# The last pair of feed-forward columns: three plain tiles summed and normed ahead of the last four half products, gates and splits by thirds

### What does this kernel compute?

```python
def conv_ffn(x, prev, w_up, conv_w, conv_b, w_down):
    a, b = jnp.split(x @ w_up, 2, axis=-1)          # D_FF = 2816 columns each
    a_full = jnp.concatenate([prev, a], axis=1)
    conv = conv_b
    for j in range(CONV_WIDTH):
        conv = conv + a_full[:, j:j + L] * conv_w[j]
    h = jax.nn.gelu(conv) * b
    return h @ w_down, a_full[:, -(CONV_WIDTH - 1):]
# in each layer:
    x = layer_norm(ALPHA * x + m, ...)              # m: the mixer's output
    x = layer_norm(ALPHA * x + f, ...)              # f: conv_ffn's output
```

### Which lines change?

For the last column, TensorE does the down products of the first three tiles (`last_lead`, both columns) after product 2, and products 3 to 6 come after them; the other six tiles follow (`last_rest`). VectorE adds these three tiles and takes their statistics behind `u2`, and puts their norms between `u3`, `corners`, `c12` and the second convolution. In every column the gelu, gate and split run by thirds of 384 tokens, where they ran on 768 and 384, and the first convolution is done as two thirds. The last column's down weights are loaded after product 1, into the place of A11 and A12. In layer 0 the transposes of normed tiles start at tile 4, where they started at tile 2, the last four follow the sums, and one weight unit of the next mixer is loaded later.

```diff
-            at = spare + 3 * size
+            at = a_at[layer] + 4 * block_bytes        # down2: the last column's down weights
...
         def last_sum(x):
-            return bank[(6, 7, 4, 5)[x] if x < 4 else 6 + x % 2]
+            return bank[4 + x % 4 if x < 2 * LEAD else 6 + x % 2]
...
# SyncE
                 f = NFF - 1
-                product_done(f, 3)
+                product_done(f, 2)
                 for hf in range(2):
                     down_half(layer, hf, f, down2[layer][2])
                 if layer == 0:
+                    product_done(f, 5)
                     gla_unit(0, 0)
                     product_done(f, 6)
-                    gla_unit(1, D // 2)
...
                             sp.wait_ge(down_pe, DOWN_ALL)
+                            gla_unit(1, D // 2)
...
# TensorE, last column
                 for half in (1, 2):
                     up_plain(layer, f, 2, half)
-                for x in range(2, NPROD):
+                product(layer, f, 2)
+                last_lead(layer)
+                for x in range(3, NPROD):
                     product(layer, f, x)
-                down_last(layer)
+                last_rest(layer)
...
+            def last_lead(layer):
...
+                for x in range(4):
+                    last_part(layer, x, 0)
+                pe.wait_ge(F["down_lo"].sem, F["down_lo"].at(f + 1, 2))
+                pe.wait_ge(F["h_lo"].sem, F["h_lo"].at(f + 1, 1))
+                for x in range(2 * LEAD):
+                    if x >= 4:
+                        pe.wait_ge(down_added, base + x - 3)
+                        last_part(layer, x, 0)
+                    last_part(layer, x, 1).then_inc(down_pe, 1)
+
+            def last_rest(layer):
...
+                for t in range(LEAD, NT):
+                    if t % LEAD == 0:
+                        pe.wait_ge(F["h_lo"].sem, F["h_lo"].at(f, t // LEAD + 1))
                     for hf in range(2):
                         x = 2 * t + hf
...
+                        pe.wait_ge(down_added, base + (x - 1 if t > LEAD else x - 2))
+                        last_part(layer, x, 0)
+                        last_part(layer, x, 1).then_inc(down_pe, 1)
+                        if layer == 0 and hf == 0 and t > LEAD:
+                            next_operand(t - LEAD - 1)
+                    if t == LEAD:
...
+                    if layer == 0 and t == 2 * LEAD:
+                        gla_first(0)
                 if layer == 0:
+                    next_operand(5)
+                    gla_first(1)
                     gla_first(NC - 1)
...
# gla_first
-                        if c == 1 and (done, k) in (("q_proj", 0), ("q_proj", 6)):
-                            next_operand(NT - 2 if k == 0 else NT - 1)
+                        if c == 1 and (done, k) in (("r_pe", 4), ("q_proj", 0), ("q_proj", 6)):
+                            next_operand({("r_pe", 4): 6, ("q_proj", 0): 7, ("q_proj", 6): 8}[done, k])
...
# ScalarE, last column
                 group(f)
-                lead_b(f)
                 gelu(f, 0)
                 for hf in range(2):
                     round_down(F, layer, hf, f, down2[layer])
+                lead_b(f)
+                gelu(f, 1)
+                wait("m", f, 3)
                 round_h(f, 0, h2_hi)
+                for t in range(LEAD):
+                    ln_std_of(t, (2 * layer + 1) * NT + t)
+                round_h(f, 1, h2_hi)
                 end_of(f)
-                round_h(f, 1, h2_hi)
+                round_h(f, 2, h2_hi)
                 last_sums(layer)
...
# VectorE, every column
+                def conv_part(f, part):
+                    wait("a_lead" if part == 0 else "c11", f, 1)
+                    first = part * HT
+                    conv(f, f"conv{part}", ((cv[:, third_of(part)], lambda j: ax[:, first + j:first + HT + j]),))
...
                     multiply(f, 0)
+                    multiply(f, 1)
                     c12(f)
                     conv_second(f)
-                    rest_h(f, 0, hi, lo)
-                    multiply(f, 1)
-                    rest_h(f, 1, hi, lo)
+                    rest_h(f, 0)
+                    rest_h(f, 1)
+                    multiply(f, 2)
+                    rest_h(f, 2)
...
# VectorE, last column
-                conv_first(f)
+                conv_part(f, 0)
+                conv_part(f, 1)
+                multiply(f, 0)
                 u2(f)
-                u3(f)
-                corners(f)
-                finish(f, h2_hi, h2_lo)
-                last_sums(layer)
+                rest_h(f, 0, h2_hi, h2_lo)
...
+                for t in range(LEAD):
+                    for hf in range(2):
+                        add_last(t, hf)
+                        stats_of(t, hf)
+                u3(f)
+                normalize(0)
+                corners(f)
+                multiply(f, 1)
+                normalize(1)
+                rest_h(f, 1, h2_hi, h2_lo)
+                c12(f)
+                conv_second(f)
+                normalize(2)
+                multiply(f, 2)
+                add_last(LEAD, 0)
+                rest_h(f, 2, h2_hi, h2_lo)
...
+                for t in range(LEAD, NT):
+                    if t > LEAD:
+                        add_last(t, 0)
+                    stats_of(t, 0)
+                    if t > LEAD:
                         normalize(t - 1)
+                        if layer == 0:
+                            operand(t - LEAD - 1)
+                    add_last(t, 1)
+                    stats_of(t, 1)
                 normalize(NT - 1)
                 if layer == 0:
-                    for t in (NT - 2, NT - 1):
-                        take_transposed(t, JOB_G + 2 * t, operand_bank(t))
+                    for t in range(NT - LEAD - 1, NT):
+                        operand(t)
```

More of the change, by code:

```diff
@@ L291, in build @@
             x_full[layer]["B12"] = x_full[layer]["T3"]
-            lo_at = {name: a_at[layer] + 2 * n * block_bytes for n, name in enumerate(A_BLOCKS)}
+            lo_at = {name: a_at[layer] + 2 * n * block_bytes for n, name in enumerate(("A21", "A22", "A11", "A12"))}
             hi_at = {name: v + block_bytes for name, v in lo_at.items()}
@@ L418, in ffn_signals @@
                     sig[name] = Signal(sig[own].sem, len(parts), x)
-            for name, base in (("conv_a", 0), ("mult_a", 3), ("conv_b", 4), ("mult_b", 7)):
-                sig[name] = Signal(sig["conv"].sem, 8, base)
+            for name, base in (("conv0", 0), ("conv1", 3), ("mult0", 6), ("mult1", 7), ("conv2", 8), ("mult2", 11)):
+                sig[name] = Signal(sig["conv"].sem, 12, base)
             return sig
@@ L1434, in down_last @@
[L1434 to L1439, removed]
+                    last_part(layer, x, 0)
                 pe.wait_ge(F["down_lo"].sem, F["down_lo"].at(f + 1, 2))
                 pe.wait_ge(F["h_lo"].sem, F["h_lo"].at(f + 1, 1))
-                for t in range(NT):
+                for x in range(2 * LEAD):
[3 more added lines that the diff above has]
+                    last_part(layer, x, 1).then_inc(down_pe, 1)
@@ L1443, in down_last @@
+            def last_rest(layer):
+                F = {k: v.layer(layer, NFF) for k, v in FSIG.items()}
+                f, base = NFF - 1, layer * DOWN_ALL + (NFF - 2) * SUM2
+                for t in range(LEAD, NT):
+                    if t % LEAD == 0:
+                        pe.wait_ge(F["h_lo"].sem, F["h_lo"].at(f, t // LEAD + 1))
                     for hf in range(2):
                         x = 2 * t + hf
-                        if x >= 4:
-                            pe.wait_ge(down_added, base + (x - 3 if x < 6 else x - 1))
-                            part(x, 0)
@@ new lines, in last_rest @@
+                        last_part(layer, x, 0)
[3 more added lines that the diff above has]
+                    if t == LEAD:
+                        pe.wait_ge(F["kept"].sem, F["kept"].at(f, 1))
+                        pe.wait_ge(F["c11"].sem, F["c11"].at(f, 1))
+                        pe.wait_ge(F["c21"].sem, F["c21"].at(f, 1))
+                        for b in range(6):
+                            if b >= 3:
+                                pe.wait_ge(tails_cp, 6 * layer + b - 2)
+                            for x in range(4 if b < 5 else 2):
+                                last = nc.tensor.transpose(bank[b % 3][0:TAILS, x * P:(x + 1) * P], tails[:, 4 * b + x, :], ident[:, :])
+                            last.then_inc(tails_pe.sem, 1)
+                        if layer == 0:
+                            pe.wait_ge(down_added, base + 2 * LEAD)
@@ L1767, in lead_a @@
                     if not first:
-                        wait("conv_a", f - 1, 3)
+                        wait("conv0", f - 1, 3)
                     activate(ax[:, 2:2 + LT], up_bank("z"), ACT.Copy).then_inc(F["a_lead"].sem, 1)
@@ L1773, in lead_b @@
                     if not first:
-                        wait("mult_a", f - 1, 1)
```

(81 more changed lines are left out.)

58 lines of the change are left out of this document (26 added, 32 removed).

### What did one profiled run look like?

The page is one execution under the profiler, slowest core; times in us unless marked ns, Lnnn a source line. Parts: engine busy times, 40 slices in busy tenths (PEclk is TensorE's granted clock), DMA queues, the critical chain, the costliest instruction groups (busy, mean ns, idle before and its releaser), DMA issues.

```text
span 2913.2 us, 53899 instructions
## 1 busy us (share of the span) xinstructions
PE 2794.5 (96%) x19617; PEld 2541.8 (87%) x19617; DVE 2177.3 (75%) x3234; ACT 1017.2 (35%) x1990; POOL 933.4 (32%) x562
## 2 busy tenths in 40 slices
PE   8999999997999999999979999999799999999996
PEld 8999999886999999999967888888699999999994
DVE  5888888867677777777776667676677777777777
ACT  4455444523323332333323334441323333333321
POOL 2111221214433443333323222230543333444430
PEclk9999999998999999999999999999899999999998
DMA  4112111230222222222222211213022222222222
GB/s 130 46 44 59 44 44 44 80 106 29 84 75 72 75 73 75 77 74 74 72 71 80 75 31 46 75 69 104 29 87 75 76 72 73 75 72 72 74 67 75
DMA packets 290738, 202.03 MB, mean 69 GB/s; under 512 B 12088, under 2 KB 268176, under 8 KB 290576
## 3 DMA queue, kind: packets, MB, share of 16 engines
q1 hardware_dynamic: 290652, 200.80, 23.1%
HBM read 181.48 MB, written 19.28 MB: 69 GB/s over the span
## 4 chain that ended last, share of the span: by engine, by line
PE 73%; DVE 16%; issue 5%; ACT 4%; DMA 0%; POOL 0%; DVEq 0%; ACTq 0%; SPq 0%
PE psum L970 16%; PE psum L972 16%; PE psum L971 16%; PE psum L1339 7%; PE psum L1340 7%; PE psum L1341 7%; DVE h_c L2027 2%; ACT h_c L1502 2%; DVE h_c L2044 1%; DVE stats L1949 1%; DVE x_full_T L2350 1%; DVE tm L2511 1%; DVE tm L2270 1%; DVE tm L2520 1%; DVE tm L2540 1%
## 5 line engine op out<-in xcount | busy, mean ns | idle before, releaser
L2447 DVE TENSOR_TENSOR tm<-tm,psum 128x512 f32<-128x512 f32 x720 | 472.2, 682 | 109.8 <-PE psum L972 102.1
L861 POOL TENSOR_TENSOR ring_hi<-ring_raw,ones 128x1024 fp32r<-128x1024 f32 (+1 forms) x47 | 101.3, 2155 | 730.7 <-DMA ring_raw<-in_hgrn_w_in 410.6
L970 PE MATMUL psum<-down_hi,h_hi 128*128 128x512 f32 x792 | 317.4, 401 | 11.5 <-DVE tm L2540 11.5
L972 PE MATMUL psum<-down_hi,h_lo 128*128 128x512 f32 x792 | 317.0, 400 | 0.0
L971 PE MATMUL psum<-down_lo,h_hi 128*128 128x512 f32 x792 | 315.8, 399 | 0.0
L970 PE MATMUL psum<-ring_hi,xt_hi 128*128 128x256 f32 (+1 forms) x864 | 283.6, 328 | 0.0
L972 PE MATMUL psum<-ring_hi,xt_lo 128*128 128x256 f32 (+1 forms) x864 | 275.2, 318 | 0.0
L971 PE MATMUL psum<-ring_lo,xt_hi 128*128 128x256 f32 (+1 forms) x864 | 274.9, 318 | 0.0
L897 POOL TENSOR_TENSOR up_lo1A<-up_full1A,up_hi1A 128x512 fp32r<-128x512 f32 x88 | 136.3, 1560 | 366.8 <-DVE up_full1S L2341 293.1
L897 POOL TENSOR_TENSOR up_lo0A<-up_full0A,up_hi0A 128x512 fp32r<-128x512 f32 x88 | 135.1, 1546 | 367.0 <-DVE up_full0S L2341 291.4
L2377 DVE SCALAR_TENSOR_TENSOR cv<-ax,params,cv 128x128 f32<-128x128 f32 (+2 forms) x264 | 220.9, 864 | 15.5 <-DVE cv L2375 6.1
(11 more groups left out here) (304 smaller groups left out, 7445.9 us busy)
## 6 DMA issues: line engine op xcount, KB each, us to landing
up_full0A<-in_ffn_w_up SPq DMA_DIRECT2D x88, 256.0 KB, 2.9
up_full0S<-in_ffn_w_up SPq DMA_DIRECT2D x88, 256.0 KB, 2.9
down_raw<-in_ffn_w_down SPq DMA_DIRECT2D x88, 256.0 KB, 2.9
up_full1A<-in_ffn_w_up SPq DMA_DIRECT2D x88, 256.0 KB, 2.9
up_full1S<-in_ffn_w_up SPq DMA_DIRECT2D x88, 256.0 KB, 2.9
tm<-in_x_prompt SPq DMA_DIRECT2D x16, 512.0 KB, 7.0
ring_raw<-in_hgrn_w_in SPq DMA_DIRECT2D x16, 512.0 KB, 5.3
ring_raw<-in_hgrn_w_in SPq DMA_DIRECT2D x32, 256.0 KB, 3.9
```

The source lines that it names most:

```text
L861: nc.gpsimd.tensor_tensor(ring_hi[slot][:, 0:width], ring_raw[slot][:, 0:width], ones[:, :].to_broadcast([P, width]), ALU.mult).then_inc(u ...
L970: nc.tensor.matmul(dst, w_hi, x_hi, start=start, stop=False)
L972: return nc.tensor.matmul(dst, w_lo, x_hi, start=False, stop=stop)
L2447: V.tensor_tensor(cols, cols, sum_of(x)[:, :], ALU.add).then_inc(down_added, 1)
```

### How long did it take before?

| | |
|---|---|
| time, median of 3 | 2912.06 us |
| the profiled execution's own time | 2915.36 us |
| its span in the trace | 2913.2 us |
| TensorE (matmul) busy | 2794.5 us, 96% |
| VectorE busy | 2177.3 us, 75% |
| ScalarE busy | 1017.2 us, 35% |
| GpSimd busy | 933.4 us, 32% |
| chain that ended last | TensorE 73%, VectorE 16%, issue 5%, ScalarE 4% |

### What was expected?

TensorE was taken to bound the feed-forward loop, VectorE the end of each layer, with TensorE's projections a second limit in layer 0. Layer 1's -7 and layer 0's +1 gave -6 us, 2906 us; range 2900 to 2911.

### Did it help?

The kernel needs nearly the same time, 0.33% more.

The changed kernel took 2925.61 us (median of 10 runs) beside 2914.17 us of the kernel before in the same runs: a ratio of 1.0033, 95% interval [1.0023, 1.0043]. The forecast was 2906 us. The profiled execution has a span of 2925.3 us; VectorE's busy time in it rose from 2177.3 to 2288.6 us, TensorE's from 2794.5 to 2802.4 us.

A forecast was written before the change was run, and what follows sets the result against it.

The forecast's parts named there:

- layer 0's end: Layer 0's next-mixer projections: the last third starts between 2 us sooner and 3 us later, about +1 us.
- Layer 1: Layer 1's end: three tiles' sums and norms fill VectorE's slack among the last products; end about 2903, 7 us sooner.
- The terms: Layer 1: first sum 3.3 us behind product 2; then 48.6 us of sums and norms, about 6.4 us of column work.
- the step that failed: Layer 0: second third's projections start only after the last norm, one more transpose inside; last third about +1 us.
- VectorE's wait while TensorE projects the first third: Layer 0: the first third starts right behind the third tile's split, so the 5.08 us wait grows to some 8 us.
- The columns: Feed-forward loop: five short VectorE instructions more per column lie off its path, costing 0.
- The rival: Layer 0's projections behind the last norm, plus thirds' extra instructions, outweigh layer 1's gain: 2917 us; chance of slower 0.08.

### Why was the prediction wrong: layer 0's end was forecast 1 us longer and came out 13.8 us longer?

The main cause of the slower time is layer 0's end, between its last up products and the next mixer's queries: 93.6 us before, 107.4 us after. With the new order of the last pair of columns in layer 1 alone (and thirds everywhere) the kernel took 2913.06 us, level with before (0.9997 [0.9988, 1.0006]); with it in layer 0 alone 2932.61 us (1.0067 [1.0054, 1.008]).

**Layer 1: right.** The forecast was that sums and norms of three tiles fill VectorE's slack among the last products, minus 7 us. Layer 1's end went from 73.3 to 65.9 us, minus 7.4. The terms fit too: the first sum was forecast 3.3 us behind product 2 and came 3.4 us behind that product's first corner sum.

**Layer 0: the step that failed.** A third is 384 of the 1,152 tokens. The forecast said that the second third's projections for the next mixer would begin only after the last norm, and that the last third's would then begin about 1 us later than before. They began 15.7 us later (1569.43, before 1553.77). What failed is the price of the lost overlap. Before, the second third's projections began 8.75 us ahead of the last norm's end, and TensorE worked beside VectorE; now they began 1.25 us behind it. That overlap of 10.0 us is gone, so for +1 us VectorE's last norm would have had to end 9 us sooner, and nothing in the forecast gave that: it had 7 us for layer 1, and in layer 0 some 3 us more of a wait against them. It ended 3.4 us later.

Of the 15.7 us, 1.9 lie ahead of this stage. Counted from layer 0's last up product, the 13.8 us are the 10.0 us of overlap, 1.5 us by which the last norm ends later, and 2.2 us by which the second third's projections take longer (13.69 us to the last third's start, before 11.47). Of these 2.2 us, 1.8 are TensorE's clock: it had been idle for 5.93 us and did its first twelve matmuls in 3.82 us at a granted clock of 0.50 (the 1.2 GHz level), where before, with no idle time ahead of them, the same twelve took 2.07 us at 1.00 (2.4 GHz). The forecast had nothing for this.

VectorE's first sum came 12.7 us sooner and the end of its last norm 3.4 us later, so 16.1 us went on the way:

- 6.5 us are no loss but the gates, splits and second convolution of the last column, now behind the first sum; the forecast had them for layer 1, with 6.4.
- 5.8 us: VectorE's wait while TensorE projects the first third grew from 5.08 to 10.84 us; 8 had been forecast. Of the growth 3.4 us come from their later start beside VectorE's work, about as forecast. The other 2.4 us were not forecast: the projections took 10.77 us where they took 8.36, since TensorE, idle for 4.37 us ahead of them, ran their first 5.5 us at a granted clock of 0.52 (mostly the 1.2 GHz level), before at 1.00. With these projections in pieces between the sums, layer 0's end was 3.4 us shorter.
- 2.7 us: VectorE's wait for tile 4's sum, since TensorE waits 4.02 us for ScalarE's copies of the transposed tails. Not forecast. Most of it is GpSimd's doing too: the copies come behind the second convolution of the next item, and with GpSimd's first splits held back the wait was 0.55 us. Copying the tails ahead of the last gelu also removed it but delayed the gelu, and gained nothing.
- 4.9 us: two waits for GpSimd. The second convolution's first tap took 3.71 us where it takes 0.67 us alone, and the last norm's second half 3.17 us where it takes 1.28, each while GpSimd split a weight unit. Not forecast. With the first splits held until the last gate was done layer 0's end was 4.1 us shorter, with the late split moved behind two fills that wait for the last norm 3.2 us.
- In the other direction about 3.8 us: two fewer splits of transposed tiles (1.2 us each) before the last norm, and about 1.5 us of a wait that the kernel before had in its first norm.

That the order "tile 5's transpose after all sums" cost the overlap shows in a kernel with the transposes one tile sooner and nothing else changed: the second third's projections began 6.1 us ahead of the last norm's end again, and layer 0's end was 4.0 us shorter, although a wait of 4.34 us for a store took back part of it. The parts do not add up, since a wait that is taken away uncovers the next. The GpSimd edits, the transposes caught up to two tiles behind the sums, the first third in pieces and the tails' copies behind the last gelu together brought layer 0's end to 83.8 us, 9.8 us shorter than before the change, and the kernel to 2900.88 us, 0.9941 [0.9926, 0.9956]. There the second third's projections ran at a granted clock of 1.00; no run sets the clock's share apart from the rest.

**The columns: forecast 0, measured about 1 us in each layer.** Five more VectorE instructions in each column were forecast to lie off the path, and in the loop they do: VectorE's busy time grew by 111 us in all, most of it in the loops, and the columns of a layer took 777.9 and 778.5 us, against 776.4 and 777.3. In layer 0, 0.9 of the 1.5 us lie in the first column, where the corner sum `u2` stands behind the first convolution, now in two parts: TensorE's product 3 starts 40.6 us behind the layer's first up product, before 39.7. With `u2` put ahead of that convolution the columns became 3.5 and 5.3 us shorter. The thirds did cost more at layer 0's end, where VectorE is the limit: with thirds alone it took 99.0 us against 93.6, since more instructions each met a split on GpSimd. Thirds alone made the kernel 4 us slower (1.0014 [1.0004, 1.0023]).

**The rival.** The sentence that told of a slower end, layer 0's projections pushed behind the last norm and the thirds' extra instructions, named this mechanism and gave it 2917 us; measured were 2925.61. The forecast gave a slower end a chance of 0.08, though the order in the diff made it certain that the projections would stand behind the last norm; only their price was open.

What is left open: the next mixer's heads, which the change does not touch, took 291.4 to 296.7 us in the profiled executions of these kernels, 293.6 before and 296.3 after. No run here tells whether those 2.7 us belong to the change.

### What carries over to other kernels?

When work is moved ahead, follow the other engine's list of instructions past the moved piece: the gain on the busy engine is real only if the work that used to run beside its end (here 8.75 us of projections) still starts there. A block that one engine does in one piece between two short pieces of another's input is a wait of its whole length (10.8 us here); in small pieces over four tiles it disappeared. Judge a change that serves several stages by each stage's length in the trace: here one stage gained 7.4 us, as forecast, and another lost 13.8.

### What did the runs show of the hardware?

VectorE instructions that read two operands of SBUF, or a tensor and scalars, took much longer when they met a GpSimd instruction: a tap of the second convolution took 3.71 us beside GpSimd's splits and 0.67 us with these held back. In the loops the 128x384 convolution tap took 1.41 us on average, with GpSimd splitting for 39% of the time, and 0.47 us alone in the first column; a sum that reads PSUM kept its 0.68 us beside a split (at 1548.24 us). Rows of the loop in the changed kernel (groups by form: busy us, mean ns of one, idle before) show it:

```profile
L2406 DVE TENSOR_SCALAR cv<-ax,params 128x384 f32<-128x384 f32 x34 | 47.8, 1405 | 2.1
...
L2406 DVE TENSOR_SCALAR cv<-ax,params 128x256 f32<-128x256 f32 x17 | 7.0, 414 | 0.6
```

The larger tile takes 3.4 times as long as one of two thirds its size. Before, when both thirds were one tap of 768 tokens, it took less than either of them takes now:

```profile
L2375 DVE TENSOR_SCALAR cv<-ax,params 128x768 f32<-128x768 f32 x17 | 15.2, 894 | 0.0
```

That the loop's taps wait for GpSimd is read from these means; no run held GpSimd back in the loop. The Trainium skill, "SBUF — State Buffer", section "Who interferes with whom", says that VectorE and GpSimd share one pair of SBUF ports as an exclusive lock, held for a whole instruction, and that VectorE needs the pair for instructions with two SBUF inputs and for some with one; the one that comes second waits. The traces agree: the last norm's 3.17 us ended 1.09 us behind GpSimd's split (1550.01 + 3.39), nearly its own length of 1.28 us, and without that split it took 1.28 us. So cutting an instruction in parts beside a busy GpSimd may multiply the waits, which in the loops cost little only because TensorE is the limit there.

ScalarE's change between gelu and square root shows as a table load of 1.28 us; the change adds two in each layer (78 in all, before 74), and neither shows on the chain at layer 1's end.
